# Sample rows of projections in shared strips, tokens handed over tile by tile at the norms, and the twelfth expert block's result added on chip

**Profile.** One profiled execution on the slowest core, in us unless ns is written; L12 is line 12 of the kernel. 1 busy time (PEld: TensorE's weight loads), 2 busy tenths in 40 slices (PEclk: granted clock), 3 DMA queues, 4 the chain that ended last, 5 costly groups with the idle time before them and its releaser, 6 DMA issues.

```text
span 1954.2 us, 27750 instructions
## 1 busy us (share of the span) xinstructions
PE 1832.1 (94%) x10158; PEld 1473.4 (75%) x10158; DVE 1317.2 (67%) x1743; ACT 922.1 (47%) x1241; POOL 71.8 (4%) x104
## 2 busy tenths in 40 slices
PE   7999987999999989999888988999999999999994
PEld 4665656999874477877645777888888888888883
DVE  4543776877432465778552345888888898888985
ACT  2223110000010155776445125877878778787772
POOL 0100010000110000000000001000000000000001
PEclk9999978999999998999899688999999999999997
DMA  5523354776682342333879246999999999999992
GB/s 187 198 87 91 87 124 153 252 273 169 189 302 86 115 143 87 130 109 113 310 266 325 103 146 250 371 376 382 388 372 366 372 386 387 368 372 367 387 377 99
DMA packets 198371, 472.15 MB, mean 242 GB/s; under 512 B 12499, under 2 KB 78287, under 8 KB 196890
## 3 DMA queue, kind: packets, MB, share of 16 engines
q1 hardware_dynamic: 189698, 428.77, 61.2%
q0 software_dynamic: 8576, 42.11, 6.7%
HBM read 455.81 MB, written 29.78 MB: 248 GB/s over the span
## 4 chain that ended last, share of the span: by engine, by line
PE 76%; DVE 5%; issue 2%; ACT 2%; DMA 1%; SPq 1%; POOLq 0%; POOL 0%; DVEq 0%; ACTq 0%
PE bank L2421 69%; PE bank L2424 7%; ACT arena L2970 1%; SPq L2276 1%; DVE arena L1578 1%; DVE uT L2691 0%; DMA arena<-in_cache_nsa 0%; DMA ring<-in_cache_nsa 0%; DMA ring<-scr_y,mem_all 0%; ACT ring L2970 0%; DVE rtmp L2687 0%; DVE ring L2007 0%; DVE uT L1578 0%; DVE ring L1995 0%; DVE arena L1516 0%
## 5 line engine op out<-in xcount | busy, mean ns | idle before, releaser
L2421 PE MATMUL bank<-arena_r 128*128 128x448 f32 (+2 forms) x3176 | 775.6, 357 | 12.7 <-DVE uT_r L672 10.1
L2421 PEld LDWEIGHTS bank<-arena_r 128*128 128x128 f32 x3176 | 584.1, 189 | 73.2 <-DVE uT_r L672 10.5
L1887 DVE TENSOR_TENSOR ring_r<-ring,arena_r 128x1792 fp32r<-128x1792 f32 (+1 forms) x216 | 436.0, 2049 | 48.4 <-ACT arena_r L2970 47.0
L2970 ACT ACTIVATE arena_r<-ring 128x1792 fp32r<-128x1792 f32 (+1 forms) x216 | 369.0, 1726 | 137.7 <-PE bank L2421 118.2
L2970 ACT ACTIVATE arena<-bank 64x256 f32<-64x256 f32 (+11 forms) x419 | 177.8, 434 | 368.6 <-PE bank L2421 202.1
L2421 PE MATMUL bank<-arena 128*128 128x256 f32 (+16 forms) x1486 | 246.9, 358 | 9.3 <-ACT arena L2970 4.0
L2421 PE MATMUL bank<-ring_r,arena_r 128*128 128x448 f32 (+1 forms) x840 | 246.1, 374 | 0.0
L2421 PEld LDWEIGHTS bank<-arena 128*128 128x128 f32 (+9 forms) x1486 | 160.8, 162 | 66.6 <-issue 39.3
L1887 DVE TENSOR_TENSOR arena_r<-arena,arena_r 128x1792 fp32r<-128x1792 f32 (+1 forms) x72 | 138.4, 1935 | 57.2 <-ACT arena_r L2970 55.8
L2421 PEld LDWEIGHTS bank<-ring_r,arena_r 128*128 128x128 f32 x840 | 157.7, 188 | 22.0
L2421 PE MATMUL bank<-arena_r,ring_r 128*128 128x264 f32 x528 | 151.0, 286 | 0.0
(11 more groups left out here) (380 smaller groups left out, 1682.3 us busy)
## 6 DMA issues: line engine op xcount, KB each, us to landing
ring<-in_w_moe_gu SPq DMA_DIRECT2D x144, 896.0 KB, 6.8
ring<-in_w_moe_d SPq DMA_DIRECT2D x60, 1024.0 KB, 7.2
ring<-in_cache_nsa SPq DMA_DIRECT2D x176, 256.0 KB, 4.7
arena<-in_w_moe_gu SPq DMA_DIRECT2D x48, 896.0 KB, 6.7
ring<-in_w_ffn_gu SPq DMA_DIRECT2D x22, 1024.0 KB, 6.6
arena<-in_cache_nsa SPq DMA_DIRECT2D x80, 256.0 KB, 6.0
ring<-in_w_in_a SPq DMA_DIRECT2D x8, 1536.0 KB, 6.7
arena<-in_w_moe_d SPq DMA_DIRECT2D x12, 1024.0 KB, 7.4
```

Of the source, the lines that this page charges most:

```text
L1887: V.tensor_tensor(unit_low(c), unit_slot(c), unit_high(c), ALU.subtract).then_inc(S("m_sp"), 1)
L2421: return nc.tensor.matmul(out, lhsT, rhs, start=first, stop=last, **kw_)
L2970: return nc.scalar.activation(out, in_, fn, **kw_)
```

**Starting point.**

| what | us or share |
|---|---|
| median of 3 runs | 1959.46 (1955.51 to 1961.95) |
| profiled execution | 1956.1, its span 1954.2 |
| TensorE matmul (PE) busy | 1832.1, 94% |
| VectorE (DVE) busy | 1317.2, 67% |
| ScalarE (ACT) busy | 922.1, 47% |
| mean granted clock of TensorE | 0.954 |

**Task.**

```python
for i in range(DEPTH):                              # 2
    up, us = rmsnorm(xp, norm_mix[i]), rmsnorm(xs, norm_mix[i])
    # layer A: q, k, v, o, gates, memory query = u @ w_in_a
    # layer B: q, six key/value parts, gates, memory query = u @ w_in_b
    ...
    xp = xp + concatenate([hp, memory_p]) @ w_out[i]
    xs = xs + concatenate([hs, memory_s]) @ w_out[i]
    # layer A: x += swiglu(rmsnorm(x, norm_ffn), w_ffn_gu, w_ffn_d)
    # layer B: x += sum over the top 2 of 8 experts of gate * swiglu(...)
y = rmsnorm(x, norm_final)                          # all of it in float32
```

**Modification.** Three things. In layer A's v and in layer B's keys and values (and layer B's gates) the sample tokens' groups of the two or three weight chunks run together, one chunk to each strip of 32 columns of the array. Three norms signal each finished tile, and their readers wait tile by tile; at the dense SwiGLU ScalarE takes over the high part of the tokens. The twelfth block's result isn't stored: the other results are fetched during that block, beside a zeroed last block, and its own is spread over the tokens by matmuls with a matrix of gates.

```diff
 # layer A, v (TensorE)
+                if n < 4:
+                    for k in range(KT):
+                        m = mm(bank[n % 2][:, 0:384], uT[:, k, P * (n % 2):P * (n % 2) + P], w[:, k, :], k == 0, k == KT - 1)
+                    m.then_inc(S("v_mm"), 1)
+                if n == 4:
+                    w2 = [got(f"v{c}") for c in range(2)]
+                    for k in range(KT):
+                        for c in range(2):
+                            m = mm(bank[0][32 * c:32 * c + TS, 0:384], uT[:, k, TP:NT], w2[c][:, k, :], k == 0, k == KT - 1)
+                    m.then_inc(S("v_mm"), 1)
...
 # layer B, keys and values (TensorE)
+                elif t == 12:
+                    w3 = [got(f"bkv{c}") for c in range(3)]
+                    for k in range(KT):
+                        for c in range(3):
+                            m = mm(bank[0][32 * c:32 * c + TS, :], uT[:, k, TP:NT], w3[c][:, k, :], k == 0, k == KT - 1)
+                    m.then_inc(S("bkv_mm"), 1)
                 beside(t)
...
 # layer B, cache pages (SyncE)
-                        sp.wait_ge(*done("bkv_mm", 6 + 3 * half))
+                        sp.wait_ge(*done("bkv_mm", 7))
...
 # first norm (TensorE); the router waits in the same way for "u4"
-            pe.wait_ge(S("nrm_out"), 1)
             w = got("gxa")
             pe.wait_ge(*done("mt_ev", 9))
             for k in range(KT):
+                pe.wait_ge(*done("u0", k + 1))
...
 # norm before the dense SwiGLU (VectorE)
-            norm(2, xT[:, :, :], NT, uT[:, :, :], FFN0, lambda: piece(0))
-            split(V, link, "u_split0", uT[:, :, :], uh, uT_r[:, :, :])
...
+            for k in range(KT + 1):
+                if k < KT:
+                    V.scalar_tensor_tensor(uT[:, k, :], xT[:, k, :], gain[:, FFN0 * KT + k:FFN0 * KT + k + 1], rstd[:, :], ALU.mult, ALU.mult)\
+                     .then_inc(S("u2"), 1)
+                if k:
+                    dve.wait_ge(*done("uh", k))
+                    V.tensor_tensor(uT_r[:, k - 1, :], uT[:, k - 1, :], uh[:, k - 1, :], ALU.subtract).then_inc(S("u_low"), 1)
+            dve.wait_ge(S("u_low"), KT)
             piece(1)
...
 # dense SwiGLU, first column block (TensorE)
+            if j == 0:
+                for k in range(KT):
+                    pe.wait_ge(S("u_low"), k + 1)
+                    for u in range(2):
+                        out, w_h, w_l = bank[u][:, 0:NT], whi[:, 0, u * KT + k, :], low[:, u * KT + k, c0:c0 + P]
+                        mm(out, w_h, uh[:, k, :], k == 0, False)
+                        mm(out, w_h, uT_r[:, k, :], False, False)
+                        m = mm(out, w_l, uh[:, k, :], False, k == KT - 1)
...
 # last expert block (TensorE)
+                    if c == 18 and not more:
+                        pe.wait_ge(*done("m_si", e * GUJ + GUJ))
+                        pe.wait_ge(*done("f_w"))
+                        for i in range(3):
+                            rows = P if i < 2 else TS
+                            m = tr(bank[0][:, P * i:P * i + rows], w_last[0:rows, i, :], rows)
+                        m.then_inc(S("wt_mm"), 1)
+                    if c in (18, 20, 21) and not more:
+                        turn_tokens(e, (18, 20, 21).index(c))
...
+                pe.wait_ge(*done(f"f_acc{i}"))
+                for half in range(2):
+                    pe.wait_ge(*done(f"f_ye{half}"))
+                    mm(bank[x_bank[i][half]][0:rows, :], w_turned[:, i, 0:rows], y_e[:, 512 * half:512 * half + 512]).then_inc(S("f_mm"), 1)
...
 # end (VectorE)
-            weigh_y(0)
+            for i in range(3):
+                weigh_y(i)
+            dve.wait_ge(*done("m_pe", BLOCKS * UNITS))
+            dve.wait_ge(S("m_st"), 16 * BLOCKS)
+            link(V.tensor_copy(y_e[:, 512:D], bank[5][:, :]), "f_ye1")
             dve.wait_ge(S("ld_gain"), 16)
-            weigh_y(1)
-            scale_y(0)
-            scale_y(1)
-            weigh_y(2)
-            scale_y(2)
+            for i in range(3):
+                last_y(i)
+            for i in range(3):
+                scale_y(i)
...
 # fetch by index (GpSimd)
-            pool.wait_ge(S("m_st"), 16 * (BLOCKS + 1))
-            pool.wait_ge(*done("m_pe", BLOCKS * UNITS))
+            nc.gpsimd.memset(zeros, 0.0).then_inc(S("zero"), 1)
+            pool.wait_ge(S("zero"), 1)
+            pool.dma_start(scr_y[P * (BLOCKS - 1):P * BLOCKS, :], zeros).then_inc(S("st_u"), 16)
+            pool.wait_ge(S("st_u"), 112)
+            pool.wait_ge(S("m_st"), 16 * BLOCKS)
```

More of the change, by code:

```diff
@@ L43 @@
 SHARED = {
-    "proj_mm": (("g_mm", 3), ("qk_mm", 16), ("v_mm", 6), ("o_mm", 8), ("woa_mm", 8),
-                ("bg_mm", 3), ("bq_mm", 6), ("bkv_mm", 9), ("wob_mm", 8)),
+    "proj_mm": (("g_mm", 3), ("qk_mm", 16), ("v_mm", 5), ("o_mm", 8), ("woa_mm", 8),
+                ("bg_mm", 3), ("bq_mm", 6), ("bkv_mm", 7), ("wob_mm", 8)),
     "turn_mm": (("set_mm", 17), ("cvh_mm", 1), ("cvo_mm", 4), ("bT_mm", 1), ("qks_mm", 1),
-                ("kn_mm", 2), ("kd_mm", 4), ("ms_pt1", 1), ("ke_mm", 4), ("om_mm", 6), ("ur_mm", 6), ("xr_mm", 3)),
+                ("kn_mm", 2), ("kd_mm", 4), ("ms_pt1", 1), ("ke_mm", 4), ("om_mm", 6), ("ur_mm", 6), ("wt_mm", 1), ("xr_mm", 3)),
@@ L54 @@
+    "proj_ev": (("woa_ev", 8), ("bq_ev", 6), ("bkv_ev", 7), ("wob_ev", 8)),
     "turn_ev": (("set_ev", 8), ("cvo_ev", 4), ("kn_ev", 2), ("kd_ev", 8), ("om_ev", 6)),
-    "once_dve": tuple((n, 1) for n in (
-        "mt_s", "pre0", "ms_q0", "ms_d0", "bd0", "ms_p0", "ms_pte0", "ms_oc0", "bT_ev", "mixm0", "vsw", "qk_done", "n_s", "bd", "hsq0", "hsq", "den", "u_split0",
+    "once_dve": tuple((n, KT if n in ("u0", "u2", "ul", "u4") else 1) for n in (
+        "u0", "mt_s", "pre0", "ms_q0", "ms_d0", "bd0", "ms_p0", "ms_pte0", "ms_oc0", "bT_ev", "mixm0", "vsw", "qk_done", "n_s", "bd", "hsq0", "hsq", "den", "u2",
@@ L62 @@
+        "m_ex", "f_w", "f_acc0", "f_acc1", "f_acc2", "f_ye1", "f_s0", "f_s1", "f_s2", "f_rc0", "f_y0", "f_rc1", "f_y1", "f_rc2", "f_y2")),
+    "copied": (("mt_ev", 9), ("qk_ev", 16), ("v_ev", 5), ("o_ev", 8)),
     "pool_in": (("ld_gb", 48), ("st_fill", 96)),
@@ L221, in chunk_list @@
     for c in range(3):
-        std(f"bkv{c}", ("bkv_mm", 3 * c + 3), wb, 768 + 512 * c, 1280 + 512 * c)
+        std(f"bkv{c}", ("bkv_mm", 7), wb, 768 + 512 * c, 1280 + 512 * c)
     for m in range(4):
@@ L424, in build @@
         urow = area(P, 3, D)
-        area(P, 2 * D)
+        tail = area(P, 2 * D)
         xhi = area(P, UHIGH, USIZE, base=arena_r)
@@ L460, in build @@
         gain_row = memT.rearrange("p k n -> p (k n)")[:, D:2 * D]
-        y_a = ring[:, 0, 0:3 * D].rearrange("p (i d) -> p i d", i=3)
-        y_b = ring[:, 1, 0:3 * D].rearrange("p (i d) -> p i d", i=3)
+        y_a = urow
+        y_b = [tail[:, 0:D], tail[:, D:2 * D], mem_all[:, 1024:1024 + D]]
+        zeros = tail[:, 0:D]
+        w_last, w_part, w_turned = oneh, eq[:, 0, :, :], eq[:, 1, :, :]
         y_o = ring[:, 2, 0:3 * D].rearrange("p (i d) -> p i d", i=3)
@@ L649, in split_mm, with gate_up @@
             return m
-        def gate_up(mm, signal, j, low):
+        def gate_up(pe, mm, signal, j, low):
             c0 = (j % 2) * P
[L654 to L657, removed]
+            if j == 0:
[6 more added lines that the diff above has]
+                        m = mm(out, w_l, uh[:, k, :], False, k == KT - 1)
+            else:
+                for u in range(2):
+                    m = split_mm(mm, bank[2 * (j % 2) + u][:, 0:NT], KT,
+                                 lambda k: (whi[:, j % 2, u * KT + k, :], low[:, u * KT + k, c0:c0 + P]),
+                                 lambda k: (uh[:, k, :], uT_r[:, k, :]))
             m.then_inc(S(signal[0]), signal[1])
@@ L985, in layer_b_pe @@
             mem_project(mm, w, 1, 1)
-            pe.wait_ge(S("nrm_out"), 4)
+            pe.wait_ge(S("nrm_out"), 2)
             w = got("gxb")
@@ L991, in layer_b_pe @@
             for k in range(KT):
[L992 to L995, removed]
+                for c in range(3):
+                    mm(bank[4][32 * c:32 * c + NQ, 0:TS], w[:, k, NQ * c:NQ * c + NQ], uT[:, k, TP:NT], k == 0, k == KT - 1)
+                m = mm(bank[4][96:96 + TS, 0:36], uT[:, k, TP:NT], w[:, k, 0:36], k == 0, k == KT - 1)
             m.then_inc(S("bg_mm"), 1)
@@ L1006, in layer_b_pe @@
                     w = got(f"bq{t // 3}")
-                if t >= 6 and t % 3 == 0:
-                    w = got(f"bkv{t // 3 - 2}")
-                if t >= 2:
+                if t in (6, 8, 10):
+                    w = got(f"bkv{t // 2 - 3}")
+                if 2 <= t < 13:
                     pe.wait_ge(*(done("bq_ev", t - 1) if t < 8 else done("bkv_ev", t - 7)))
[L1011 to L1014, removed]
+                c0, a = (t % 3) * P, P * (t % 2)
+                if t < 6:
+                    for k in range(KT):
                         m = mm(bank[t % 2][:, 0:NT], w[:, k, c0:c0 + P], uT[:, k, :], k == 0, k == KT - 1)
-                    else:
```

(160 more changed lines are left out.)

23 lines of the change are left out of this document (7 added, 16 removed).

**Estimate beforehand.** The prediction took TensorE, busy for 94% of the span, as the bound over most of it; strips 15 us, norms and end 10.5 us made together 33 us of 1959.5, so 1926.5 us, between 1911 and 1943.

**After the run.** Run time went down by 1.7%.

The changed kernel took 1924.53 us (median of 4 runs, 1920.87 to 1936.71) beside 1957.49 us: ratio 0.9834, 95% interval 0.981 to 0.9858, so 28 to 37 us less. The profiled execution took 1920.87 us, its span 1919.1 us; TensorE's mean granted clock was 0.96.

What follows compares the result with a forecast made beforehand.

Steps and rivals of the forecast that it cites:

- the strips: Sample tokens' projections in layers A and B: shared column strips overlap, saving 19 us of TensorE, less 4: gain 15 us.
- the norms: Three norms handed over by tiles: about 3 us at the first, 2 before the FFN, 2.5 before the router.
- The end: After the last expert matmul: 30.6 us becomes some 16 us, with 4 us more TensorE for transposes; gain 10.5 us.
- the transposes that enter the last block: Last expert block: 24 transposes inserted, costing 4 us more of TensorE.
- late cache pages: First cache pages fetched after the strips, not some 20 us sooner; with layer A's evictions, 4 us taken away.
- layer A's evictions: Layer A has evictions to wait for; with the later cache pages, 4 us taken from the 19 us saved.
- The subtraction: 4 us taken from the strips' 19 us, for later first cache pages and layer A's evictions.
- Layer A's strips: Layer A's sample projections, in two strips: TensorE time falls from 10.7 us to about 5.5 us.
- the first norm: TensorE waits 4.2 us at the first norm; handing over by tiles saves about 3 us.
- the one before the dense SwiGLU: Norm before the FFN, 10.06 us wait: matmuls start some 6 us earlier, second column block awaits VectorE's weight split; 2 us kept.
- the router's: Norm before the router, 6.3 us wait: handing over by tiles saves 2.5 us, the tail of eight VectorE operations.

**Why the prediction was right, and which terms were off.**

The change made the kernel 32.5 us faster (ratio 0.9834, interval 0.981 to 0.9858, of 1957.5 us), and 33 us were forecast. The cause is the sum of three parts, each measured alone on the kernel before: tile-by-tile norms 12.5 us (ratio 0.9936), the last block's result kept on chip 8.6 us (0.9956), and the shared strips 7.6 us (0.9961), together 28.7 us, 3.8 us short of the whole, which lies within the intervals of the parts (8 to 17, 6 to 11 and 4 to 11 us). That the total came out within 1 us of the forecast is luck: two terms of the sum were off in opposite directions, the strips by 7.4 us and the norms by 5.0 us.

- **The end: forecast 10.5 us, right.** The forecast counted a tail of 30.6 us that becomes some 16 us, less 4 us for the transposes that enter the last block. The tail became 15.6 us, and from the first expert matmul to its beginning the experts took 741.0 us for 736.4. The stretch from the first expert matmul to the end went from 767.0 to 756.6 us, and to 756.8 us where this part alone was made. The fetch by index (6.27 us on the chain before) no longer stands on the chain, since eleven of the twelve results are there a block earlier.
- **The strips: forecast 15 us, measured 7.6 us; this is the step that failed.** The forecast took the 19 us of TensorE that the strips free and subtracted 4 us for late cache pages and for layer A's evictions. The freed time was right: 21.1 became 7.0 us and 10.7 became 5.3 us. The subtraction named the wrong wait. Cache pages were waited for as before (5.7 and 2.4 us before, 5.6 and 2.4 us after); nor do both halves of the first pages come later, as the forecast had it: counted from the stage's start, the first half was fetched some 10 us later, the second some 20 us sooner. What the forecast left out is cover.

  The projection groups of the last two steps, one of prompt tokens and one of sample tokens, had filled the time in which VectorE prepares the samples' memory attention; with seven groups for nine, these steps have none. TensorE then waited 1.29 and 6.25 us for VectorE. The granted clock did the rest: it falls to 0.50 at small matmuls ahead of these waits in both kernels, but only in the kernel before did a projection group follow that brought it back. Over the last 28 us of that stage it was 0.68, for 1.00 before, and TensorE's busy time in the stage fell by 10.5 us only. So layer B's stage, with 14 us less to stream in the strips, got only 3.5 us shorter (143.8 to 140.3 us; 138.6 us with the strips alone, and 143.8 to 146.7 us in the four traces with nine groups).

  The proof is a run in which two of the remaining groups were put behind the strips, with no matmul less: the waits went, the granted clock over the last 28 us was 0.94, the stage took 134.5 us. With the strips alone that move took the kernel from 1950.16 us (ratio 0.9961, 0.9942 to 0.998) to 1943.15 us (0.9908, 0.9882 to 0.9934).
- **Layer A's strips** lost a little: the 5.4 us saved in busy time shortened the stage from the gates to the gate transposes by 3.4 us (147.6 us with the norms alone, 144.2 us with layer A's strips and the changed end as well). In the rows without the strips the last sample matmuls of 8 columns already start between small matmuls of 32 columns (152.43 and 152.46 us with the norms alone), so part of their time was shared before. That this is the whole reason is not shown; layer A's strips were not run by themselves.
- **The norms: forecast 7.5 us, measured 12.5 us (8 to 17).** The forecast gave 3 us to the first norm, 2 us to the one before the dense SwiGLU and 2.5 us to the router's. The waits there, 4.20, 10.06 and 6.33 us, became 1.46, 4.62 and 3.51 us, 11.0 us less. At the first norm the 32 matmuls behind the wait also took 7.07 us for 8.76, at a granted clock of 1.00 for 0.81. The reason for keeping only 2 of 6 us before the dense SwiGLU was that the second column block still waits for VectorE's next weight split. It does, but for 1.03 us (0.60 with the norms alone): the first block's 48 matmuls take over 7 us, and VectorE has all but finished by then. Together the rows give 12.1 us with the norms alone. The mechanism was right, and the term was sized from the order of the work, without VectorE's times in this stretch.

The Trainium skill, in "TensorE: Matmul & The Clock Gate", section "Measured speedup vs the span model", gives 2.38 times for three strips of columns with 512 moving columns. This case's trace shows 21.1 / 7.0 = 3.0 times in a steady run of them (float32, 8 columns in each strip), and the measurement decides.

What stays open: the profiled pair differs by 35.1 us, more than the parts explain. In the long attention stage (422.3 us before, 414.7 after), the change touches only the router's wait, 2.8 us of the 7.6. Four runs with the changed code there took 414.7, 417.1, 422.5 and 422.9 us; from the shortest to the longest TensorE's busy time rose from 378.1 to 386.5 us for the same matmuls, at a granted clock of 0.93 and 0.91. So some 5 us of that difference are most likely the execution's and not the change's.

**What to carry to other kernels.**

Busy time removed from the engine that bounds a kernel is worth what the next wait leaves of it: before counting it, read what the other engines do in that stretch, and ask which small steps the removed work was covering. Packing saves most when work that doesn't depend on those steps is left to stand between them; moving two groups gave here about as much again as the packing alone (7.0 and 8.2 us by the medians). Work that only the last of many equal blocks holds up (a store, a fetch by index, a weighted sum) can run during that block for the other eleven.

**What the runs showed of the hardware that was not expected.**

Matmuls with 8 stationary columns ran beside others of 32 columns in another strip without any care taken for it. In the kernel before, layer B's sample group starts while the small matmuls ahead of it still run; the program writes the group's result to partitions 0 to 7 and theirs to 64 to 95:

```profile
635.41 0.38 PE L2421 MATMUL bank<-arena 128*32 128x256 f32 x1
635.61 0.59 PE L2421 MATMUL bank<-ring,uT 128*8 128x512 f32 x1
635.62 0.60 PE L2421 MATMUL bank<-arena 128*32 128x256 f32 x2
```

The second starts at 635.61 us and lasts 0.59 us; the third starts 10 ns later. Three strips of 512 columns cost hardly more than one: 7.0 us for all 48 records, where 16 of them alone took 7.03 us.

The lower clock outlasted the work at which it fell. In the changed kernel TensorE was busy without a gap from 632.0 to 645.2 us, and yet the granted clock fell from 1.00 (the level of 2.4 GHz) to 0.50 (1.2 GHz) at 641.7 us, among matmuls of one moving column. It then stayed at 0.50 through the waits of 1.29 and 6.25 us and the transposes between them. Eight transposes of the form `128*64 128x128` took 1.91 us there, for 1.04 us in the kernel before, where a projection group had run ahead of them and the clock was back at 1.00.
